# Sixty-four instead of forty-eight sample-side columns of the expert layer on the gathered path

## The edit

The split of the tokens moves: 64 tokens are gathered and 224 are dense. This makes 56 routing groups instead of 60, and 16 gathered groups of 4 instead of 12. The units stand at every sixth or seventh value tile (16, 22, 29, ... 113) instead of every ninth (16, 25, ... 115).

```diff
@@ -45,11 +45,11 @@
 GRP = 4
 
 
-NE = 48
+NE = 64
 ND = NT - NE
 GROUPS = ND // GRP
 EGROUPS = NE // GRP
-UNIT_TILES = [16 + 9 * g for g in range(EGROUPS)]
+UNIT_TILES = [16 + 13 * g // 2 for g in range(EGROUPS)]
 SUM_AT = UNIT_TILES[-1] + 2
 STAGE = 4
 EXP_AT, TURN_AT, ROUTE_AT = 43, 45, 48
```

## What the kernel has to compute

```python
def one(hx):                                   # hx: normed tokens
    qq = (hx @ wq).reshape(pb, PEER_HEADS, 2, PEER_HALF)
    s = jnp.einsum('nhcd,hckd->nhck', qq, sub_keys)
    s1, i1 = lax.top_k(s[:, :, 0], PEER_TOPK)
    s2, i2 = lax.top_k(s[:, :, 1], PEER_TOPK)
    cand = s1[..., :, None] + s2[..., None, :]          # flattened to 256
    cidx = i1[..., :, None] * PEER_NKEYS + i2[..., None, :]
    top, sel = lax.top_k(cand, PEER_TOPK)
    eidx = jnp.take_along_axis(cidx, sel, axis=-1)
    g = jax.nn.softmax(top, axis=-1)
    a = gelu(jnp.einsum('nd,nhkd->nhk', hx, u_tab[eidx]))
    return jnp.einsum('nhk,nhkd->nd', g * a, v_tab[eidx])
```

## Baseline

| | before |
|---|---|
| time, median of 3 runs | 1253.69 us (1251.35 to 1257.79) |
| profiled execution: its own time, and its span | 1253.69 us, 1251.5 us |
| TensorE busy (matmul) | 1229.2 us, 98% |
| TensorE weight loads busy | 1144.5 us, 91% |
| VectorE, ScalarE busy | 799.5 us (64%), 630.7 us (50%) |
| GpSimd busy | 390.4 us, 31% |
| HBM traffic, mean over the span | 192 GB/s |

### Profiler output for the unedited kernel

One profiled execution on the slowest core, in us unless ns is written; L12 is line 12 of the kernel. 1 busy time (PEld: TensorE's weight loads), 2 busy tenths in 40 slices (PEclk: granted clock), 3 DMA queues, 4 the chain that ended last, 5 costly groups with the idle time before them and its releaser, 6 DMA issues.

```text
span 1251.5 us, 24630 instructions
## 1 busy us (share of the span) xinstructions
PE 1229.2 (98%) x9111; PEld 1144.5 (91%) x9111; DVE 799.5 (64%) x1429; ACT 630.7 (50%) x1289; POOL 390.4 (31%) x388
## 2 busy tenths in 40 slices
PE   7999999999999999999999999999999999999998
PEld 5688998978999999999999999999999889998897
DVE  6445465655784999997666777744555555555455
ACT  5333464522553544457777777744544444444443
POOL 3420335341000688873000000000434355543510
PEclk9999898999999999999999999999999999999999
DMA  8661836654554346465444444455878778887773
GB/s 322 206 204 53 129 125 225 218 200 139 202 200 159 115 148 193 145 190 162 127 137 142 128 139 138 129 171 171 285 233 272 253 257 265 261 278 251 259 236 123
DMA packets 101735, 237.44 MB, mean 190 GB/s; under 512 B 35056, under 2 KB 47408, under 8 KB 100912
## 3 DMA queue, kind: packets, MB, share of 16 engines
q1 hardware_dynamic: 78672, 189.46, 47.4%
q0 software_dynamic: 15680, 43.01, 10.7%
q10 hardware_dynamic: 7264, 3.40, 1.2%
HBM read 229.39 MB, written 10.59 MB: 192 GB/s over the span
## 4 chain that ended last, share of the span: by engine, by line
PE 89%; issue 2%; POOL 2%; DVE 2%; ACT 1%; SPq 1%; DMA 1%; ACTq 0%; DVEq 0%
PE ps L1974 23%; PE ps L1979 12%; PE ps L2064 9%; PE ps L2056 9%; PE ps L1538 5%; PE ps L2058 5%; PE ps L2059 4%; PE ps L2028 4%; POOL w_lo L534 2%; PE ps L1791 2%; PE ps L2077 2%; PE ps L1684 1%; PE ps L1558 1%; PE ps L1653 1%; PE ps L1646 1%
## 5 line engine op out<-in xcount | busy, mean ns | idle before, releaser
L881 ACT ACTIVATE w_hi<-ring 128x1024 fp32r<-128x1024 f32 x280 | 296.7, 1060 | 377.1 <-issue 207.3
L1337 DVE TENSOR_TENSOR w_lo<-ring,w_hi 128x1024 fp32r<-128x1024 f32 x232 | 284.0, 1224 | 272.4 <-ACT w_hi L881 272.4
L1974 PE MATMUL ps<-h_hi,w_hi 128*128 128x288 f32 x1088 | 300.3, 302 | 0.5 <-ACT w_hi L881 0.5
L1974 PE MATMUL ps<-h_lo,w_hi 128*128 128x288 f32 x1024 | 278.7, 296 | 0.0
L1974 PEld LDWEIGHTS ps<-h_hi,w_hi 128*128 128x128 f32 x1088 | 204.9, 188 | 1.2 <-ACT w_hi L881 1.0
L1974 PEld LDWEIGHTS ps<-h_lo,w_hi 128*128 128x128 f32 x1024 | 192.7, 188 | 0.0
L534 POOL TENSOR_TENSOR w_lo<-ring,w_hi 128x1024 fp32r<-128x1024 f32 x48 | 133.4, 2792 | 147.3 <-ACT w_hi L881 147.1
L1979 PE MATMUL ps<-h_hi,w_lo 128*128 128x288 f32 x1088 | 166.6, 295 | 2.3 <-POOL w_lo L534 1.9
L1979 PEld LDWEIGHTS ps<-h_hi,w_lo 128*128 128x128 f32 x1088 | 152.5, 188 | 3.5 <-POOL w_lo L534 3.1
L550 POOL DMA_INDIRECT arena<-act_kept,aux x48 | 51.4, 1071 | 322.2 <-DMA act_kept<-arena 307.3
L543 POOL DMA_INDIRECT arena<-in_v,aux x96 | 100.7, 1049 | 147.8 <-PE ps L2077 122.0
(11 more groups left out here) (361 smaller groups left out, 2290.3 us busy)
## 6 DMA issues: line engine op xcount, KB each, us to landing
ring<-in_uT SPq DMA_DIRECT2D x128, 512.0 KB, 3.4
ring<-in_v SPq DMA_DIRECT2D x128, 512.0 KB, 4.3
ring<-in_wout SPq DMA_DIRECT2D x32, 512.0 KB, 3.4
ring<-in_wT SPq DMA_DIRECT2D x28, 512.0 KB, 4.2
ring<-in_wtok SPq DMA_DIRECT2D x8, 512.0 KB, 4.4
arena<-in_cache_slc_v POOLq DMA_DIRECT2D x64, 64.0 KB, 2.3
arena<-in_cache_cmp_k POOLq DMA_DIRECT2D x48, 64.0 KB, 3.1
act_kept<-arena SPq DMA_DIRECT2D x32, 96.0 KB, 3.8
```

What stands on the lines that cost most here:

```text
L881: act.activation(w_hi[e % 2][:, :], ring[:, (W_O + e) % RING, :], ACT.Copy).then_inc(S["w_high"], 1)
L1337: dve.tensor_tensor(w_lo[e % 2][:, :], ring[:, (W_O + e) % RING, :], w_hi[e % 2][:, :].bitcast(F32), ALU.subtract)\
L1974: last = pe.matmul(ps[:, bank, 0:NT], w_hi[e % 2][:, k * P:(k + 1) * P], mov[:, k, :], start=(k == 0 and mov is mov_hi), stop=False, skip_ ...
```

## A guess before measuring

TensorE was taken to bound the last phase. Narrower tiles -21.9, routing -4.2, units +8.4 and waits +16 summed to -1.7 us, no change that matters: 1252 us, between 1241 and 1263.

## Measured

New time over old: 1.0114, so slower.

The kernel took 1267.2 us after the change (median of 4 runs, 1266.73 to 1269.08) and 1252.5 us before (4 runs, 1250.76 to 1257.79). The ratio is 1.0114, 95% interval 1.0082 to 1.0147: slower by 1.1%, and outside the predicted range of 1241 to 1263 us.

The account below looks back on a forecast made before the run.

Parts of the forecast that it names:

- Where the waits fall: TensorE at the gathered units: seven of the eight short intervals wait about 2.0 us each for the second half of rows.
- GpSimd's chain of issues: Gathers on GpSimd: the eighth row gather starts 13.6 us after the group's first and lands a median 4.4 us later, 18.0 us.
- What a wait costs: TensorE at short intervals: about 2.0 us idle plus perhaps 0.3 us to restart, seven times, some 16 us more.
- What narrower tiles save: Value tiles on TensorE: 768 columns fewer per pair of tiles save 0.34 us, over 64 pairs 21.9 us.
- the column rule: Value-tile matmuls on TensorE: each column costs about 0.446 ns, taken from 480-column matmuls at 0.219 us and 240-column ones at 0.112.
- Units and routing: Four more gathered units at 2.1 us each add 8.4 us; four fewer routing groups at 1.05 us each save 4.2 us.
- The prediction's slow case: Gathers contend with weight loads, land in 5.7 us; short periods wait 3.6 us, long 1.1: another 17 us, near 1269; slower 0.23.

## Review

### Why the prediction was wrong

The prediction was 1252 us, no change that matters: 21.9 us less for narrower value tiles, 4.2 us less for four routing groups, 8.4 us more for four gathered units, 16 us more for waits at the short intervals. The kernel went from 1252.5 to 1267.2 us.

- **The main cause of the measured outcome is the spacing of the units.** At intervals of six value tiles (17.7 us) TensorE reaches the second half of the gathered rows before it has landed (18.4 to 19.7 us after GpSimd restarts), idles, and then runs for a while at half clock. With the change's columns, units and gathers kept and the units put at every seventh tile, the kernel took 1249.2 us, 18.0 us less. With only the spacing of the change put into the kernel before, it took 1266.2 us, 13.7 us more than the 1252.5 us of that kernel.
- **Where the waits fall: right, their length partly by luck.** The prediction named seven waits, at the six-tile intervals except the last, and about 16 us; seven came, at those places, with 15.4 us of idle TensorE. The reason it named, GpSimd's chain of issues, holds too: with all eight row gathers issued ahead of the four activation gathers the same spacing cost 1248.4 us. But two misses offset each other. The intervals lasted 17.67 us and not 17.1, which makes each wait 0.6 us shorter; and the last row gather landed 4.6 to 6.4 us after its start, 5.5 on average, and not 4.4, which makes it 1.1 us longer.
- **What a wait costs: too low.** The step counted idle time and 0.3 us to restart. After five of the seven waits the granted clock was 0.50, and matmuls started 0.22 us apart instead of 0.11. The waits cost 10.2 us beyond the idle time, nearly all of it behind those five, so the term was 25.6 us and not 16. The Trainium skill, in "TensorE: Matmul & The Clock Gate", section "HAM oscillation — how this bites in real kernels", describes a kernel in which each wait for a DMA makes TensorE's clock fall to half. This trace agrees in part: the clock was 0.50 behind five waits of 2.10 to 2.84 us and stayed at 1.00 behind two of 1.03 and 1.73 us.
- **What narrower tiles save: the step that failed most.** It took the difference between a wide and a narrow matmul, 0.446 ns a column, and applied it below 240 columns as well. Between 480 and 448 columns it held roughly (0.219 to 0.208 us, 0.35 ns a column); between 240 and 224 it did not (0.112 to 0.111 us), and 32 of the 40 matmuls of a pair of tiles are narrow ones. A pair went from 5.34 to 5.22 us, 7.7 us over 64 pairs instead of 21.9. With eight matmuls of every value tile of the kernel before cut to 128 columns the time fell only to 1249.9 us and the value phase by 2.4 us, where the column rule said 51 us less. In the kernel before, matmuls of 128 moving columns came every 0.115 us with 128 weight columns each and every 0.075 us with 32, so there the weight columns set the pace; for the value tiles this is likely, but not shown. The Trainium skill, in "TensorE: Matmul & The Clock Gate", section "LDWEIGHTS (loading the stationary operand)", takes the time of a weight load from its own columns alone; by its rule 128 of them take about 107 ns, as an estimate. The trace agrees nearly: 0.111 us a matmul at 224 moving columns.
- **Units and routing: right.** A unit cost 2.01 us (17.67 us less six tiles of 2.61), four of them 8.0 (8.4 forecast). The stage with the routing lost 3.7 us (4.2 forecast).
- **The prediction's slow case had the right time, but another sum.** It reached 1269 us by gathers that land late (5.7 us) and by seven-tile intervals that wait as well. The gathers did land late, with 5.5 us on average at the seven waits. But no seven-tile interval waited, as one without a wait lasts 20.3 us and not the 19.6 of the forecast; the half clock, which that case did not have, stood in its place.

The measured terms (tiles, routing, units, waits) are -7.7, -3.7, +8.0 and +25.6 us, 22.2 in all; the traced value phase and routing show +22.3. The difference of the medians is 14.7. In the traced executions the gap lies in the first 400 us, before the changed code: the traced executions reached the same matmul there at 395.0 us (the changed kernel) and 397.8 us (the new spacing alone), and at 399.5 to 406.0 us in the four kernels with hardly any waits, the one before included. Whether waits late in the kernel have to do with that was not tested; it stays open.

Without the waits the change is worth almost nothing for the value phase: 361.7 us with seven-tile spacing against 360.7 before, because 8 us of units eat what the tiles save. The 3 us that this kernel gains on the one before fit the 3.7 us of the routing groups.

### What to carry to other kernels

Where a single buffer is refilled by a chain of indirect transfers that one engine issues in turn, set the period of its consumer against that chain: restart, issue of everything ahead of the last needed transfer, and landing. Issue what is needed next first, and what can wait afterwards. Before a narrower moving side is counted as a saving, look for the smallest spacing that matmuls with the same weight loads have shown, and price an idle TensorE with the clock behind it.

### What the runs showed that was not expected

- A matmul with its own load of 128 weight columns did not come much faster than every 0.11 us: 0.112 at 240 moving columns, 0.111 at 224, and at 128 either 0.115 or 0.105, where most of the gain was lost again at the next matmuls. Wide ones took 0.208 at 448 and 0.219 at 480. With 32 weight columns and 128 moving ones it was 0.075.
- A wait of 2 to 3 us on gathers was mostly followed by half clock, and each fall cost 1.7 to 3.3 us beyond the idle time. It did not follow the length alone: a wait of 2.10 us was followed by 0.50, one of 2.45 us by 1.00.
- Gathers packed more densely mostly landed later: a median of 4.4 us in the kernel before and with the seven-tile spacing, 4.6 after the change, 5.1 with the new spacing alone in the kernel before, and 5.2 with the eight row gathers in one run.
